# Latent attention's values taken through the latents with unsplit value weights, and the squares of x taken piece by piece

## The chip, the cores and the metric

One Trainium2 chip; the program runs on 8 of its cores at once. Core 2g + k works on tokens 64g to 64g + 63 (its "own" tokens) and on half k of the output columns; what depends on all 256 tokens (keys, values, compressed blocks) every core works out for itself, so there is no traffic between cores. The metric is the device time of the slowest core, in microseconds. Most of a core's time is spent on bringing 313 MB of float32 weights from HBM.

## The reference, cut to what matters

```
xn = rmsnorm(x, g)                                     x: 256 x 2048
cq, ckv, kr, q_nsa, ... = split(xn @ w_in)             cq, ckv: 256 x 512
cq, ckv = rmsnorm(cq), rmsnorm(ckv)
q = (cq @ mla_w_uq)        16 heads of 192
k = [(ckv @ mla_w_uk), kr] 16 heads of 128 + 64
v = (ckv @ mla_w_uv)       16 heads of 128
o_mla = softmax(rope(norm(q)) rope(norm(k))^T * scale + causal) @ v
h   = x + (sig(g_mla) * (o_mla @ w_proj_mla) + sig(g_nsa) * (o_nsa @ w_proj_nsa)) @ w_out
out = h + (silu(hn @ w_ffn_gate) * (hn @ w_ffn_up)) @ w_ffn_down,   hn = rmsnorm(h)
```

For one head the part that is changed is o = p (ckv Wv), with p the 64 x 256 probabilities of the core's own tokens; it is equal to (p ckv) Wv.

## The kernel before, in words

**Units and their order.** Each weight matrix is cut into tiles, and a tile into units of up to 1024 columns of 128 partitions (512 KB). `schedule()` writes one order of units, phase by phase; every other piece of work (evictions, transposes, softmax parts) is a Step put into that order with `sc.add(unit, delay, step)`: delay units later than the named one, with further delays for single engines. Every engine then walks its own list in that order, strictly first in, first out, and waits on semaphores. Nothing overtakes.

**Weights and their rings.** SyncE's queue issues the loads, of one or two units each, in the order of the units. A load needs a place in one of nine rooms of SBUF (`sc.rooms`), and waits (L921) until TensorE has used the unit that held the place before. Some rooms open late: the room of 5 units over `whi` opens when the last unit of `mla_uk_last` has been used, another when the last MLA pair's values are done. While latent attention runs there is room for some 13 units of 512 KB; from then on for many more.

**Split products.** A tile whose left side is `x` (all tokens) or `ckv` is multiplied in three fp32r products: ScalarE rounds the weights to a high half (`split_hi`), VectorE makes the low half (`split_lo`, L1179), and TensorE does hi*hi, hi*lo, lo*hi (L1626 to L1628) for two blocks of 128 tokens. A split is made up to 6 units ahead of the product; ScalarE waits there for the load. All other tiles are "plain": raw float32 weights (L1636), one float32 matmul per chunk of 128 rows, which the trace records as two passes. In the trace the records say f32 for both.

**Phase 0** is the projection with `w_in`. x comes in 8 pieces of 320 KB between the first 8 loads; for each piece ScalarE makes `xT_hi`, VectorE `xT_lo`, GpSimd `xS`. Then one step, `x_squares`, squares all of x on ScalarE in two instructions (L971); the row sums of these squares on TensorE (L1667) give the scale of the RMS norm. Behind it in ScalarE's queue stand the splits of the next units.

**Phase 1** is latent attention, 8 pairs of heads in 10 slots, a software pipeline. In slot s TensorE does in this order: the transposes of pair s-1's keys (`turn_km`, twice) with the transposes of pair s-2's probabilities (`turn_probs`) between them; the tile `uk` of pair s (ckv Wk, 24 products of 256 columns); the transposes of pair s-1's query (`turn_q`); the values of pair s-2 (L1791); the tile `uv` of pair s (ckv Wv, 24 products of 256 columns); the scores of pair s-1 (L1754); the two plain units of `uq` of pair s; and five units of the compression MLP (`fk`, `fv`). VectorE copies the values of `uv` out of PSUM to `v_m` (`done_uv`). ScalarE evicts keys (`done_uk`), queries, probabilities and outputs. GpSimd does the rotations, and `turn_q` of the next slot needs its `Q_m`, for which ScalarE's `done_q` stands behind the split of the next `uk`.

The values before, for pair p, with `v_m` as stationary and the turned probabilities `pT` as moving operand:

```
for j in range(2):
    for t in range(TT):
        ins = mm(OP[:, j * OWN:(j + 1) * OWN], v_m[:, job["p"] % 2, t, j, :], pT[:, t * P + j * OWN:t * P + (j + 1) * OWN],
                 start=j == 0 and t == 0, stop=t == TT - 1)
```

**Phase 2** projects the MLA outputs while NSA attention runs, and the rest (NSA projection, `w_out`, the FFN) is plain units from `w_half`, with very little other work.

Of the kernel before, what the change touches and what calls it, by code (L numbers as in the profile page):

```python
# [16 lines left out]
F32 = mybir.dt.float32  # L17
# [111 lines left out]
for _engine, _signals in {  # L129
        "act": "x_sq x_rows hi free_act comb fill_act fill_hi gn_tanh gates gate exped pt_out o_free hid_tanh ff_tanh x_hi",  # L130
        "dve": "lo free_dve fill_dve lat_ms lat_scaled shared_key k_scaled gn_sig negmax probs hid_made cmp_ms "
               "cmp_normed h_ms h_rstd x_lo x_ms gains",
        "pool": "lat_rstd k_rstd k_roped q_roped q_ready flat_made cmp_rstd h_pow x_own x_rstd",
        "pe": "used filled scored turned valued x_summed x_meant"}.items():
    for _signal in _signals.split():
        ENGINE_OF[_signal] = _engine
# [248 lines left out]
def schedule():  # L385
# [103 lines left out]
    def scores(which, p, unit, delay, **about):  # L489
# [6 lines left out]
        job["values"] = Step("values", ("valued", "o_free"), job=job)  # L496
# [32 lines left out]
    for slot in range(PAIRS + 2):  # L529
# [8 lines left out]
        if one:  # L538
            one["turn_k"].append(sc.fill(at, 0, "turn_km", "dve", pair=one, h=1))
        if slot < PAIRS:  # L540
            p = slot
            even, odd = (p % 2,), (1 - p % 2,)
# [3 lines left out]
            pr = {"p": p, "before": pairs[-1] if pairs else None}  # L546
            pairs.append(pr)
            phase1 += uk.units
        elif slot > PAIRS:
            phase1 += left[:1]  # L550
            del left[:1]
        if one:
            one["turn_q"] = sc.fill(phase1[-1], 0, "turn_q", "act", which="mla", p=one["p"], of=one["q_norm"], old=jobs[-1] if jobs else None)
        if two:
            sc.add(phase1[-1], 0, two["job"]["values"], act=D_O)
        if slot < PAIRS:
            pr["done_uk"] = sc.empty(uk, "done_uk", "act", later=UK_LATER, pair=pr)
            phase1 += uv.units
            pr["done_uv"] = sc.empty(uv, "done_uv", "dve", pair=pr)
            pr["flat"] = flats["v"]  # L560
            pr["k_norm"] = sc.add(uk.last, UK_LATER, Step("mla_k_norm", ("k_rstd", "k_scaled", "k_roped"), pair=pr, shared=shared_key), dve=1)
        elif one:
            phase1 += left[:2]
            del left[:2]
# [9 lines left out]
    mla_uk_last = uv.last  # L574
# [78 lines left out]
    x_steps = [Step("x_piece", ("x_hi", "x_lo", "x_own"), q=q) for q in range(X_PIECES)]  # L653
# [6 lines left out]
    x_squares = sc.add(phase0[X_PIECES - 2], 0, Step("x_squares", ("x_sq",)))  # L660
# [11 lines left out]
        [(4 * UNIT, (jobs[PAIRS - 1]["values"], "valued")), (3 * UNIT, (w2v.last, "used"))],  # L672
# [24 lines left out]
def build(nc, A, out):  # L697
    sc = schedule()
    LOADS, _, _ = transfers(sc)
    with ExitStack() as ctx:  # L700
# [90 lines left out]
        v_m = over("v_m", [P, 2, TT, 2, DV], F32, 11)  # L791
# [45 lines left out]
        S, TP = ps[4], ps[5]  # L837
        OPS = {"mla": ps[5][:, 2 * P:3 * P], "nsa": ps[2][:, P:2 * P]}
# [92 lines left out]
        def _(act):  # L931
# [21 lines left out]
            for s in sc.walk("act"):  # L953
# [15 lines left out]
                elif k == "x_squares":  # L969
                    for c in (slice(0, KD // 2), slice(KD // 2, KD)):  # L970
                        ins = nc.scalar.activation(x_sq[:, c, :], x_raw[:, c, :], ACT.Square)  # L971
                    ins.then_inc(sem["x_sq"], 1)
# [163 lines left out]
                elif k == "turn_probs":  # L1136
                    job = s["job"]
                    act.wait_ge(sem["turned"], s.past(s, "turned"))
                    if job["before"]:

                        act.wait_ge(sem["valued"], s.past(job["before"]["values"], "valued"))
                    if job["which"] == "mla":
                        copy(pT[:, 0:SEQ], TP[:, 0:SEQ]).then_inc(sem["pt_out"], 1)
                    else:
                        copy(pT[:, 0:4 * P], TP[:, :])
                        copy(pT[0:CROWS, 4 * P:5 * P], TPC).then_inc(sem["pt_out"], 1)
                elif k == "values":
                    job = s["job"]
                    act.wait_ge(sem["valued"], s.past(s, "valued"))
# [22 lines left out]
        def _(dve):  # L1172
# [12 lines left out]
            for s in sc.walk("dve"):  # L1185
# [86 lines left out]
                elif k == "done_uv":  # L1272
                    pr = s["pair"]
                    dve.wait_ge(sem["used"], s.past(s["tile"].last, "used"))
                    if pr["p"] >= 2:

                        dve.wait_ge(sem["valued"], s.past(pr["before"]["before"]["job"]["values"], "valued"))
                    dve.wait_ge(sem["flat_made"], s.past(pr["flat"], "flat_made"))
                    b = ps[s["tile"].banks[0]][:, :].rearrange("p (t h n) -> p t h n", t=TT, h=2)
                    nc.vector.tensor_copy(v_m[:, pr["p"] % 2, :, :, :], b).then_inc(sem["free_dve"], 1)  # L1280
# [323 lines left out]
        def _(pe):  # L1604
# [8 lines left out]
            def products(u):  # L1613
# [3 lines left out]
                for c in range(m):  # L1617
                    w_hi, w_lo = (None if w is None else w[:, c * width:(c + 1) * width] for w in (hi, lo))
                    first, last = u["first"] and c == 0, u["last"] and c == m - 1
                    if lhs in WIDE:  # L1620
                        shared = len(tile.banks) == 1
                        for t in range(TT):
# [5 lines left out]
                            ins = nc.tensor.matmul(dst, x_lo, w_hi, start=False, stop=last, skip_group_check=shared)  # L1628
                    elif lhs in ("hk", "hv"):
# [14 lines left out]
            for s in sc.walk("pe"):  # L1644
# [126 lines left out]
                elif k == "turn_probs":  # L1771
# [13 lines left out]
                    ins.then_inc(sem["turned"], 1)  # L1785
                elif k == "values":
# [5 lines left out]
                    OP = OPS[job["which"]]  # L1792
                    if job["which"] == "mla":
                        pe.wait_ge(sem["free_dve"], s.past(job["scores"]["pair"]["done_uv"], "free_dve"))
                        for j in range(2):
                            for t in range(TT):
# [103 lines left out]
```

## Time and profile before

| what | us |
|---|---|
| runs before, median of 3 | 989.43 |
| lowest and highest of them | 974.47, 1006.47 |
| profiled execution, device time | 970.94 |
| its span on the slowest core (core 6) | 969.1 |
| spans of the eight cores | 961.9 to 969.1 |

The span runs from the first to the last instruction of a core; 1.8 us of the device time lie around it. Times of rows below are microseconds from the span's start, on core 6, unless marked ns. PE is TensorE's matmuls, DVE VectorE, ACT ScalarE, POOL GpSimd, SPq the sequencer of SyncE that issues the loads. "idle before <- X" is the engine's idle time before an instruction and what ended it. A line number can be that of a helper: L933 is every ScalarE copy, L1608 every transpose, L1636 every plain product.

### The profile page before, as it was taken

To read this page: it belongs to the slowest core of one execution; us is meant where nothing else is said; L and a number is where in the kernel's file an instruction comes from. 1 tells how busy PE (TensorE), PEld (TensorE's weight loads), DVE (VectorE), ACT (ScalarE), POOL (GpSimd) and SP (SyncE) were. 2 spreads that over 40 slices of the span, in tenths; PEclk is the share of its full clock that TensorE was granted. 3 is DMA by queue.
4 is the path that set the end of the run, shared out by engine and by line. 5 is a ranking of instruction groups with operands and counts; after the bars stand their busy time and mean duration, and the time that the engine had idled before them with its cause. 6 is when DMAs were issued, how large, how long until landed. Compare 5 with 4: busy or idle time off the path is not lost.

```text
span 969.1 us, 10748 instructions; the slowest of 8 cores (961.9 to 969.1 us)
## 1 busy us (share of the span) xinstructions
PE 816.7 (84%) x4186; PEld 432.2 (45%) x4186; DVE 272.9 (28%) x548; ACT 245.0 (25%) x531; POOL 96.9 (10%) x186
## 2 busy tenths in 40 slices
PE   8899999999999999999999997666666666666665
PEld 5666677766665567676455432111111111111111
DVE  5334433433233344555343221111111101011000
ACT  5514342334333343443133211010000000000000
POOL 2100002531000424333000000000000000000000
PEclk9999999999999999999999999999999999999999
DMA  9999999999999999989999999999999999999995
GB/s 272 276 339 338 291 312 314 298 345 338 316 342 335 317 333 320 299 271 336 335 339 342 325 344 343 338 333 342 348 337 338 340 342 338 333 342 342 342 335 192
DMA packets 49901, 314.07 MB, mean 324 GB/s; under 512 B 5695, under 2 KB 5951, under 8 KB 20987
## 3 DMA queue, kind: packets, MB, share of 16 engines
q1 hardware_dynamic: 49771, 312.87, 97.0%
q8 instruction: 33, 0.54, 0.2%
q10 hardware_dynamic: 80, 0.52, 0.2%
q14 instruction: 17, 0.14, 0.1%
HBM read 313.11 MB, written 0.26 MB: 323 GB/s over the span
## 4 chain that ended last, share of the span: by engine, by line
PE 50%; DMA 43%; issue 2%; DVE 1%; ACT 1%; SPq 1%; POOLq 1%; POOL 0%; DVEq 0%; ACTq 0%
DMA more_raw<-w_half 27%; PE ps L1636 20%; DMA raw<-w_half 10%; PE ps L1626 8%; PE ps L1628 7%; PE ps L1627 7%; PE ps L1754 3%; DMA whi_raw<-w_half 3%; PE ps L1608 2%; DMA more_raw<-w_shared 2%; PE ps L1791 2%; DMA raw<-w_shared 1%; POOLq L1466 1%; SPq L916 0%; PE ps L1631 0%
## 5 line engine op out<-in xcount | busy, mean ns | idle before, releaser
L1636 PE MATMUL ps<-more_raw,hS 128*64 128x512 f32 x432 | 106.0, 612 | 59.1 <-DMA more_raw<-w_half 57.7
L1626 PE MATMUL ps<-whi,xT_hi 128*128 128x384 f32 (+2 forms) x320 | 121.3, 379 | 7.0 <-DVE wlo L1179 5.1
L1628 PE MATMUL ps<-whi,xT_lo 128*128 128x384 f32 (+2 forms) x320 | 117.1, 366 | 0.0
L933 ACT ACTIVATE tmp<-ps 64x512 f32<-64x512 f32 (+2 forms) x71 | 33.3, 469 | 305.0 <-PE ps L1636 304.5
L1179 DVE TENSOR_TENSOR wlo<-raw,whi 128x1024 fp32r<-128x1024 f32 (+2 forms) x64 | 71.1, 1133 | 73.2 <-ACT whi L933 73.0
L1636 PEld LDWEIGHTS ps<-more_raw,hS 128*64 128x64 f32 x432 | 27.6, 137 | 133.1 <-DMA more_raw<-w_half 77.9
L1627 PE MATMUL ps<-wlo,xT_hi 128*128 128x384 f32 (+2 forms) x216 | 78.7, 364 | 0.0
L1626 PEld LDWEIGHTS ps<-whi,xT_hi 128*128 128x128 f32 x320 | 60.7, 190 | 39.0 <-issue 27.5
L933 ACT ACTIVATE whi<-raw 128x1024 fp32r<-128x1024 f32 (+2 forms) x64 | 59.0, 950 | 62.5 <-DMA raw<-w_shared 62.3
L1636 PE MATMUL ps<-more_raw,xS 128*64 128x512 f32 (+2 forms) x304 | 65.6, 559 | 0.0
L1628 PEld LDWEIGHTS ps<-whi,xT_lo 128*128 128x128 f32 x320 | 60.9, 190 | 6.5
L1636 PE MATMUL ps<-raw,hS 128*64 128x512 f32 x160 | 38.7, 603 | 23.2 <-DMA raw<-w_half 21.7
L1636 PE MATMUL ps<-raw,xS 128*64 128x384 f32 (+2 forms) x240 | 49.7, 545 | 0.0
L1179 DVE TENSOR_TENSOR more_wlo<-more_raw,whi 128x1024 fp32r<-128x1024 f32 (+2 forms) x32 | 34.5, 1112 | 42.6 <-ACT whi L933 42.6
L1636 PE MATMUL ps<-more_raw,fS 128*64 128x512 f32 x120 | 29.1, 603 | 16.7 <-DMA more_raw<-w_half 16.7
L1627 PEld LDWEIGHTS ps<-wlo,xT_hi 128*128 128x128 f32 x216 | 40.9, 189 | 3.6
L1442 DVE TENSOR_TENSOR ff_g<-ps,tmp 64x512 f32<-64x512 f32 x11 | 7.5, 683 | 120.6 <-ACT tmp L933 120.6
L933 ACT ACTIVATE whi<-more_raw 128x1024 fp32r<-128x1024 f32 (+2 forms) x32 | 29.7, 971 | 45.9 <-DMA more_raw<-w_shared 45.8
L1636 PE MATMUL ps<-whi_raw,hS 128*64 128x512 f32 x112 | 27.1, 604 | 16.7 <-DMA whi_raw<-w_half 16.7
L1449 DVE TENSOR_TENSOR tmp<-ps,tmp 64x512 f32<-64x512 f32 x11 | 7.5, 682 | 112.0 <-ACT tmp L933 112.0
L1627 PE MATMUL ps<-more_wlo,xT_hi 128*128 128x512 f32 (+2 forms) x104 | 38.5, 371 | 0.0
L1626 PE MATMUL ps<-whi,ckvT_hi 128*128 128x256 f32 x128 | 37.1, 290 | 0.0
(261 smaller groups left out, 1041.4 us busy)
## 6 DMA issues: line engine op xcount, KB each, us to landing
more_raw<-w_half SPq DMA_DIRECT2D x80, 1024.0 KB, 33.8
more_raw<-w_shared SPq DMA_DIRECT2D x56, 1024.0 KB, 12.6
raw<-w_shared SPq DMA_DIRECT2D x38, 1024.0 KB, 11.8
raw<-w_half SPq DMA_DIRECT2D x27, 1024.0 KB, 33.7
raw<-w_shared SPq DMA_DIRECT2D x34, 768.0 KB, 11.4
whi_raw<-w_half SPq DMA_DIRECT2D x18, 1024.0 KB, 33.9
more_raw<-w_shared SPq DMA_DIRECT2D x22, 768.0 KB, 10.9
raw<-w_shared SPq DMA_DIRECT2D x25, 512.0 KB, 12.0
```

The source lines that it names most:

```text
L933: return nc.scalar.activation(dst, src, ACT.Copy, **kw)
L1179: nc.vector.tensor_tensor(raw_of(u, wlo), raw_of(u, raw), hi_of(u).bitcast(F32), ALU.subtract).then_inc(sem["lo"], 1)
L1442: nc.vector.tensor_tensor(ff_g[:, s["n"] % 2, :], ps[s["tile"].banks[0]][TOP, :], tmp[TOP, s["tmp"], :], ALU.add).then_inc(sem["free_dve"], 1)
L1449: nc.vector.tensor_tensor(u, ps[s["tile"].banks[0]][TOP, :], u, ALU.add)
L1466: nc.gpsimd.drain()
L1608: return nc.tensor.transpose(dst, src, ident[0:rows, 0:rows])
L1626: nc.tensor.matmul(dst, x_hi, w_hi, start=first and not (shared and t), stop=False, skip_group_check=shared)
L1627: nc.tensor.matmul(dst, x_hi, w_lo, start=False, stop=False, skip_group_check=shared)
L1628: ins = nc.tensor.matmul(dst, x_lo, w_hi, start=False, stop=last, skip_group_check=shared)
L1636: ins = nc.tensor.matmul(dst, x, w_hi, start=c0 + c < 2, stop=c0 + c >= tile.chunks - 2, skip_group_check=True)
L1754: return nc.tensor.matmul(dst, l, r, skip_group_check=True, **kw)
L1791: return nc.tensor.matmul(dst, l, r, skip_group_check=True, **kw)
```

## The change

1. The tile `uv` of pair p moves from slot p to slot p + 2, and is no longer split: its left side is now `utS`, which is not in `SPLIT`. In slots 0 and 1 there is then no `uv` tile, in slots 8 and 9 there is one.
2. A new step `latent` in slot p + 2, behind the `uk` tile: TensorE multiplies the probabilities with the normed latents `lat_kv` (8 float32 matmuls, 128 x 128 stationary, 128 moving columns) into the whole of PSUM bank 5; ScalarE copies the 512 columns to `utS`. The second `turn_km` and `turn_q` now stand behind `latent`, and then comes `uv`: 8 float32 matmuls, the raw weights as stationary (128 x 128) and 64 columns of `utS` moving, straight to the output's place in PSUM. The old values step, `v_m` and the copy `done_uv` go away.
3. `uk` always uses bank 0 and `uq` bank 1. The room over `whi` opens with the last `uk` and no longer the last `uv`; the room that waited for the last pair's "valued" now waits for "o_free".
4. The squares of x are taken in eight parts: behind `xT_hi` of piece q those of piece q - 1, and in the last piece those of 6 and 7. `x_sq` is signalled there.

```diff
@@ schedule(), the slots
-            uk = Tile("ckv", [("mla_w_uk", 2 * p * MLA_NOPE, 2 * MLA_NOPE)], RANK // P, 4, even)
-            uv = Tile("ckv", [("mla_w_uv", 2 * p * DV, 2 * DV)], RANK // P, 4, odd)
-            uq = Tile("cq", [("mla_w_uq", 2 * p * DK, 2 * DK)], RANK // P, 2, even)
+            uk = Tile("ckv", [("mla_w_uk", 2 * p * MLA_NOPE, 2 * MLA_NOPE)], RANK // P, 4, (0,))
+            uq = Tile("cq", [("mla_w_uq", 2 * p * DK, 2 * DK)], RANK // P, 2, (1,))
...
+        else:
+            phase1 += left[:1]
+            del left[:1]
+        if two:
+            sc.add(phase1[-1], 0, two["job"]["latent"])
+            for c in range(RANK // P):
+                sc.made[f"ut{two['p']}", c] = (two["job"]["latent"], "ut_out")
+        if one:
+            one["turn_k"].append(sc.fill(phase1[-1], 0, "turn_km", "dve", pair=one, h=1))
+            one["turn_q"] = sc.fill(phase1[-1], 0, "turn_q", "act", which="mla", p=one["p"], of=one["q_norm"], old=jobs[-1] if jobs else None)
...
         if two:
-            sc.add(phase1[-1], 0, two["job"]["values"], act=D_O)
...
+            uv = Tile(f"ut{two['p']}", [("mla_w_uv", 2 * two["p"] * DV, 2 * DV)], RANK // P, 4, ())
             phase1 += uv.units
-            pr["done_uv"] = sc.empty(uv, "done_uv", "dve", pair=pr)
...
+            two["uv"] = two["job"]["values"].about["uv"] = uv
+            sc.add(uv.last, 0, two["job"]["values"], act=D_O)
...
-    mla_uk_last = uv.last
+    mla_uk_last = uk.last
...
-        [(4 * UNIT, (jobs[PAIRS - 1]["values"], "valued")), (3 * UNIT, (w2v.last, "used"))],
+        [(4 * UNIT, (jobs[PAIRS - 1]["values"], "o_free")), (3 * UNIT, (w2v.last, "used"))],
@@ ScalarE
-                elif k == "x_squares":
-                    for c in (slice(0, KD // 2), slice(KD // 2, KD)):
+
+                    for c in [quarter(n) for n in range(max(s["q"] - 1, 0), s["q"] + (s["q"] == X_PIECES - 1))]:
                         ins = nc.scalar.activation(x_sq[:, c, :], x_raw[:, c, :], ACT.Square)
-                    ins.then_inc(sem["x_sq"], 1)
+                    if s["q"] == X_PIECES - 1:
+                        ins.then_inc(sem["x_sq"], 1)
...
+                elif k == "latent":
+                    job = s["job"]
+                    act.wait_ge(sem["gathered"], s.past(s, "gathered"))
+                    if job["before"]:
+
+                        act.wait_ge(sem["used"], s.past(job["before"]["values"]["uv"].last, "used"))
+                    copy(utS[:], UT.rearrange("p (c n) -> p c n", c=RANK // P)).then_inc(sem["ut_out"], 1)
@@ VectorE: the step done_uv is taken out
@@ TensorE
+                    elif lhs.startswith("ut"):
+                        for j in range(2):
+                            ins = nc.tensor.matmul(OPS["mla"][:, j * OWN:(j + 1) * OWN], w_hi[:, j * DV:(j + 1) * DV], utS[:, c0 + c, j * OWN:(j + 1) * OWN],
+                                                   start=first and j == 0, stop=last and j == 1, skip_group_check=True)
...
+                elif k == "latent":
+                    pe.wait_ge(sem["pt_out"], s.past(s["job"]["turn"], "pt_out"))
+                    for c in range(RANK // P):
+                        for t in range(TT):
+                            ins = nc.tensor.matmul(UT[:, c * P:(c + 1) * P], lat_kv[:, t, c * P:(c + 1) * P], pT[:, t * P:(t + 1) * P],
+                                                   start=t == 0, stop=t == TT - 1, skip_group_check=True)
+                    ins.then_inc(sem["gathered"], 1)
```

## Rows read from the trace of the kernel before

**Rows 1.** The page's line of GB/s, 40 slices of 24.2 us.
```profile
GB/s 272 276 339 338 291 312 314 298 345 338 316 342 335 317 333 320 299 271 336 335 339 342 325 344 343 338 333 342 348 337 338 340 342 338 333 342 342 342 335 192
```

**Rows 2.** Who waited for whom: us in total, times, longest us.
```profile
PE ps L1636 <- DMA more_raw<-w_half: 83.6, 76, 2.1
...
PE ps L1608 <- POOL Q_m L1479: 1.6, 2, 1.2
...
SPq L921 <- PE ps L1636: 512.8, 216, 12.3
```

**Rows 3.** Stretches: busy us by engine, granted clock, DMA share, GB/s.
```profile
400.00:420.00 20.00, 18.80 (x146) 12.88 (x146) 13.25 (x31) 9.36 (x25) 8.01 (x16) 1.00 0.88 295
415.00:420.00 5.00, 5.00 (x44) 3.34 (x45) 3.00 (x8) 2.55 (x12) 2.00 (x4) 1.00 0.53 167
700.00:720.00 20.00, 13.02 (x58) 3.44 (x54) 1.37 (x2) 1.70 (x3) 0.00 (x0) 1.00 1.00 339
```

**Rows 4.** Timeline of SyncE's queue, 404 to 420 us: the loads it issues.
```profile
406.01 0.48 SPq L921 DMA_DIRECT2D more_raw<-w_shared  x1
418.83 1.19 SPq L921 DMA_DIRECT2D raw<-w_shared  x2
```

**Rows 5.** Timeline of TensorE, slot 2: start, us, line, operation, tiles, shape, count.
```profile
363.04 0.64 PE L1608 MATMUL ps<-tables,km 128*96 128x128 f32 x4
...
363.74 0.60 PE L1608 MATMUL ps<-tables,km 128*96 128x128 f32 x4
364.09 0.37 PE L1626 MATMUL ps<-whi,ckvT_hi 128*128 128x256 f32 x1
...
366.98 0.38 PE L1608 MATMUL ps<-tables,Q_m 128*96 128x128 f32 x2
367.20 1.00 PE L1791 MATMUL ps<-pT,v_m 128*128 128x64 f32 x8
368.01 0.36 PE L1626 MATMUL ps<-whi,ckvT_hi 128*128 128x256 f32 x1
...
370.99 0.30 PE L1754 MATMUL ps<-masks 128*64 128x256 bf16 x2
...
377.67 0.65 PE L1608 MATMUL ps<-tables,km 128*96 128x128 f32 x4
```

**Rows 6.** Timeline of TensorE, NSA attention.
```profile
487.68 1.08 PE L1754 MATMUL ps<-kT_n,qT 96*128 96x512 f32 x2
...
491.98 1.06 PE L1791 MATMUL ps<-pT,v_n 128*128 128x128 f32 x8
492.97 0.48 PE L1791 MATMUL ps<-pT,v_c 60*128 60x128 f32 x2
```

**Rows 7.** Timeline of ScalarE, slots 0 and 1; in brackets idle before, and what ended it.
```profile
346.91 1.06 ACT L933 ACTIVATE whi<-more_raw 128x1024 fp32r<-128x1024 f32 x1 [4.16 <-DMA more_raw<-w_shared]
...
349.65 0.57 ACT L933 ACTIVATE kT_m<-ps 96x512 f32<-96x512 f32 x1
353.64 0.38 ACT L933 ACTIVATE qT<-ps 96x256 f32<-96x256 f32 x1 [3.42 <-PE ps L1608]
```

**Rows 8.** Timeline of TensorE, slot 1.
```profile
353.21 0.40 PE L1608 MATMUL ps<-tables,Q_m 128*96 128x128 f32 x2 [0.43 <-POOL Q_m L1479]
...
356.36 0.30 PE L1754 MATMUL ps<-masks 128*64 128x256 bf16 x2
```

**Rows 9.** Timeline of ScalarE, the first 60 us.
```profile
16.02 1.06 ACT L933 ACTIVATE whi<-raw 128x1024 fp32r<-128x1024 f32 x1 [0.89 <-DMA raw<-w_shared]
...
25.84 4.55 ACT L971 ACTIVATE x_sq<-x_raw 128x2560 f32<-128x2560 f32 x2
...
57.17 2.00 ACT L933 ACTIVATE whi<-more_raw 128x1024 fp32r<-128x1024 f32 x2 [9.67 <-DMA more_raw<-w_shared]
```

**Rows 10.** Timeline of TensorE, the first 60 us.
```profile
32.74 0.55 PE L1626 MATMUL ps<-whi,xT_hi 128*128 128x512 f32 x1 [2.65 <-DVE wlo L1179]
...
59.54 0.50 PE L1626 MATMUL ps<-whi,xT_hi 128*128 128x512 f32 x1 [1.97 <-DVE more_wlo L1179]
```

More of the change, by code:

```diff
@@ L495, in scores @@
         job["turn"] = Step("turn_probs", ("turned", "pt_out"), job=job)
-        job["values"] = Step("values", ("valued", "o_free"), job=job)
+        if which == "mla":
+            job["latent"] = Step("latent", ("gathered", "ut_out"), job=job)
+            job["values"] = Step("values", ("o_free",), job=job)
+            job["read"] = (job["latent"], "gathered")
+        else:
+            job["values"] = Step("values", ("valued", "o_free"), job=job)
+            job["read"] = (job["values"], "valued")
         lhs = "om" if which == "mla" else "on"
@@ L537, in schedule @@
             sc.add(at, 0, two["job"]["turn"], act=D_PT)
[L538 to L539 removed]
         if slot < PAIRS:
             p = slot
[L542 to L546 removed]
+            uk = Tile("ckv", [("mla_w_uk", 2 * p * MLA_NOPE, 2 * MLA_NOPE)], RANK // P, 4, (0,))
+            uq = Tile("cq", [("mla_w_uq", 2 * p * DK, 2 * DK)], RANK // P, 2, (1,))
+            pr = {"p": p, "before": pairs[-1] if pairs else None, "flat": flats["v"]}
             pairs.append(pr)
             phase1 += uk.units
+        else:
+            phase1 += left[:1]
[7 more added lines that the diff above has]
+            one["turn_q"] = sc.fill(phase1[-1], 0, "turn_q", "act", which="mla", p=one["p"], of=one["q_norm"], old=jobs[-1] if jobs else None)
+        if slot < PAIRS:
+            pr["done_uk"] = sc.empty(uk, "done_uk", "act", later=UK_LATER, pair=pr)
+            pr["k_norm"] = sc.add(uk.last, UK_LATER, Step("mla_k_norm", ("k_rstd", "k_scaled", "k_roped"), pair=pr, shared=shared_key), dve=1)
         elif slot > PAIRS:
@@ L651, in schedule @@
         sc.empty(t, "done_down", "own", n=n).engines["sp"] = None
-    x_steps = [Step("x_piece", ("x_hi", "x_lo", "x_own"), q=q) for q in range(X_PIECES)]
+    x_steps = [Step("x_piece", ("x_hi",) + ("x_sq",) * (q == X_PIECES - 1) + ("x_lo", "x_own"), q=q) for q in range(X_PIECES)]
     first = x_steps[:1]
@@ L790, in build @@
         kT_m = over("kT_m", [HALF, 2, 2, 2, SEQ], F32, 3)
-        v_m = over("v_m", [P, 2, TT, 2, DV], F32, 11)
+        utS = over("utS", [P, RANK // P, P], F32, 11)
         Q_m = over("Q_m", [P, DK], F32, 15)
@@ L837, in build @@
         S, TP = ps[4], ps[5]
+        UT = ps[5][:, :]
         OPS = {"mla": ps[5][:, 2 * P:3 * P], "nsa": ps[2][:, P:2 * P]}
@@ L1139, in _ @@
                     if job["before"]:
-                        act.wait_ge(sem["valued"], s.past(job["before"]["values"], "valued"))
+                        step, signal = job["before"]["read"]
+                        act.wait_ge(sem[signal], s.past(step, signal))
                     if job["which"] == "mla":
@@ L1271, in _ @@
                     ins.then_inc(sem["k_scaled"], 1)
[L1272 to L1280, printed above, removed]
                 elif k == "done_q":
```

40 lines of the change are left out of this document (13 added, 27 removed).

## The prediction

> **What bounds the kernel now.** I read the page's line of GB/s first: its 40 slices are 24.2 us each. The second half stands at 325 to 348 nearly throughout, the first half has slices far below [rows 1]. Then the waits: TensorE waits 83.6 us for one group of the `w_half` loads alone, SyncE waits 512.8 us for TensorE to give places back [rows 2]. Both at once is a pipeline whose end is set by the stream of loads, as long as that stream never runs dry: so the end is (last moment at which the load queue was held up by a missing place) + (bytes still to come) / (full rate). The stretches show where this moment lies. The full rate is 339 GB/s, seen in a late stretch where TensorE is busy 13 of 20 us. In phase 1 the 20 us from 400 have 295 GB/s with TensorE busy for 18.8 of them, and inside them are 5 us with a DMA share of 0.53 and 167 GB/s [rows 3]. SyncE's own timeline says what happened there: it issued at 406.01 and then nothing until 418.83, waiting for a place [rows 4]. After that the rooms open and I find no such hole. So TensorE's pace in phase 1 up to about 419 us sets the end; what it does later is covered by the queue of loads. All that can be won there is what three slices of the page lack, those from 363 to 436 us with 320, 299 and 271 GB/s [rows 1]: 24.2 x (19 + 40 + 68) / 339 = 9.1 us.
>
> One slot of phase 1 (slot 2) runs from 363.04 to 377.67 us, 14.63 us [rows 5]. In order, each from its start to that of the next: `turn_km` and `turn_probs` 0.70, the second `turn_km` 0.35, `uk` 2.89 (24 products), `turn_q` 0.22, values 0.81 (8 passes), `uv` 2.98 (24 products), and 6.68 for the scores, `uq` and five units of the MLP. A slot carries 512 + 512 + 768 + 5 x 512 KB = 4.46 MB, 305 GB/s at this pace. At 339 GB/s it would take 13.1 us.
>
> **The change part by part.**
>
> *Taken out of a slot (2 to 7):* `uv` 2.98 and values 0.81, together 3.79 us.
>
> *Put in:* `latent` is 8 float32 matmuls, 16 passes, of a 128 x 128 stationary and 128 moving columns. The NSA values have this form: 8 passes start at 491.98 and the next work starts at 492.97, so 0.99 / 8 = 0.124 us a pass [rows 6], 16 x 0.124 = 1.98 us. The new `uv` is 8 matmuls, 16 passes, of 128 x 128 and 64 columns, the form of the old values: 0.81 / 8 = 0.101 us a pass, 1.62 us [rows 5]. Sum 3.60, so TensorE's own work falls by 0.19 us. The change is nearly neutral for TensorE; what it takes off is one split a slot on ScalarE (1.06 us, [rows 7]) and VectorE, which no wait of this stretch shows to be short.
>
> *The new wait:* `uv` needs `utS`, a ScalarE copy of 512 columns. Such a copy of a 96 x 512 tile takes 0.57 us, and one of a query starts at 353.64, 0.03 us after the end of its transposes' record at 353.61 [rows 7, 8]. With 0.16 us for the tail of the last latent pass (a `uk` record of 0.28 us against 2.89 / 24 = 0.12 from start to start) and 0.1 us back to TensorE (an estimate, from that 0.03 and the like) the way is 0.86 us. What covers it is `turn_km` 0.35 and `turn_q` 0.22. Left 0.29 us of wait; I take 0.31. Nothing stands ahead of the copy in ScalarE's queue that is not done by then; behind it stand the query's copy, `done_uk` (some 1.6 us later in the slot than now) and the exponentials. GpSimd and VectorE, which finish the keys behind `done_uk`, still have the new `uv`, the scores, `uq` and the five units for it, 1.62 + 6.68 us. Slot: 14.63 - 0.19 + 0.31 = 14.75 us, +0.12. Bounds: -0.2 (copy covered) and +2.5 (rival B).
>
> *Slots 0 and 1* lose their `uv` and get nothing: 2 x 2.98 = 5.96 us at most. But slot 1 is tied to the loads: ScalarE waited 4.16 us for the load of the next `uk` until 346.91, and 6.3 us later, by `done_q`, VectorE and GpSimd, came `turn_q` at 353.21, for which TensorE had to wait 0.43 us [rows 7, 8]. That load has one tile of 0.52 MB fewer before it, 1.55 us at 339 GB/s, so `turn_q` starts at 351.66. It takes 0.4, and as no `uv` covers the query's copy any more, 0.5 us of wait follow: scores at 352.6 where they now start at 356.36. Shift at the start of slot 2: 3.7 us. Bounds: 3.1 (the bytes of both tiles) and 5.5.
>
> *Up to the hole at 418.83* come three slots, -3 x 0.12 = -0.4. In the stretch of 400 to 420 TensorE stands still for 1.2 us [rows 3], for GpSimd's `Q_m` [rows 2]. `turn_q` now stands 2.3 us later in the slot (`latent` and the second `turn_km` are ahead of it), so I expect this 1.2 us to go. What is late next is `turn_probs`, which needs the probabilities behind the split of the next `uk`; it has some 0.5 us of slack. Shift of the release at 418.83: 3.7 - 0.4 + 1.2 = 4.5 us.
>
> *After the hole:* slots 8 and 9 get 2 x (1.98 + 1.62) - 2 x 0.81 = 5.6 us more for TensorE, and with waits some 6.5, so at the start of NSA attention it is 1 to 2 us later than now. That costs nothing while loads of many microseconds are under way; what it costs without this cover is these 2 us. The room over `whi` opens 4.2 us earlier in slot 7 (`uk` in place of `uv`); the rate there is already near full, so at most 0.5 us.
>
> *The squares of x:* one block of 4.55 us on ScalarE from 25.84, behind which the split waits; TensorE stands still for 2.65 us until 32.74 [rows 9, 10]. In pieces it is 8 x 0.57 us, in gaps such as the 0.89 us that ScalarE waits for the load at 16.02 [rows 9]; TensorE's gap of 2.65 us goes. But at 57.17 ScalarE waits 9.67 us for a load, and TensorE 1.97 us for it until 59.54 [rows 9, 10]: the load queue has not run dry since the start, so this landing does not move, and TensorE only waits longer. Value 0, bounds -1.5 and +1.
>
> *Sum:* 970.94 - 4.5 = 966.4 us for the profiled execution (span 969.1 and 1.8 around it). The median of the runs shown is 989.43, 18.5 above it, by scatter and not by a different program; I carry that over: 989.43 - 4.5 = 984.9, rounded **985 us**. Less than 2% (19 us) is about what a measurement of this kernel cannot tell from no change.
>
> **The rivals.**
>
> *A. The advance is lost.* For: from 339 to 363 us the loads run near the full rate (333 GB/s, [rows 1]), so TensorE two tiles earlier may only wait for the splits' loads; if the burst of issues before the hole stays where it is, nothing moves. Against: the hole is a missing place, and places come from TensorE. Time: 971, on the median's scale 989.
>
> *B. Weight loads not hidden: slower.* Nearly all of the new work is passes that load a fresh 128 x 128 stationary for 64 or 128 columns. If a load did not overlap the pass before it, a pass would cost 0.101 us for the load (the old values' whole pass, the most that it can be there) and its columns on top. Two passes of 512 columns in the NSA scores take 1.08 us [rows 6], without the tail 0.92, so 128 columns are 0.115 and 64 are 0.058: `latent` 16 x 0.216 = 3.5, `uv` 16 x 0.159 = 2.5, 6.0 in place of 3.6, and the slot is 2.5 us longer. Against the first shift of 3.7 + 1.2 it decides from 1.6 us a slot on, three slots before the hole; by slot 7 it is 5 x 2.5 - 4.9 = 7.6 us late, of which the earlier room (4.2 us in slot 7) takes off some: about +5 us, 976, on the median's scale 994. The rows that have these forms say 0.124 and 0.101 with the load in them, hence little chance. The Trainium skill, TensorE: Matmul & The Clock Gate, section on packing small matmuls (what overlaps and what doesn't), says that LDWEIGHTS overlaps with matmuls in flight only when the row group differs, which full stationaries like these never do; by that rule this case would happen. The old values at 0.101 us a pass, load and 64 columns together, speak against it.
>
> *C. All holes close.* If the splits that go and the earlier `turn_q` let the queue run full from slot 1 on, all 9.1 us come back: 962, on the median's scale 980. For: each engine but TensorE is relieved. Against: steady slots carry 4.46 MB in 14.75 us, still under the full rate, so holes stay.
>
> *D. The squares alone count.* If the 2.65 us gap went through to the end, 2 to 3 us more would come, within the range.
>
> **How the numbers follow.** Forecast (3 to 7 us less) 0.5; A 0.22; B and any other wait that makes the slots longer 0.18; C 0.1. On the profiled execution these reach from 962 to 976, on the median's scale from 980 to 994. The runs shown lie 15 below and 17 above their median, so a new median of a few runs may lie anywhere between; I take 964 to 1001. No case makes 19 us by itself; for what I have not seen and for scatter I leave 0.03 to faster by over 2% and 0.05 to slower, 0.92 within 2%.
>
> **What would show each step.** Right: no `uv` products in slots 0 and 1 and slot 2 starting near 359.3; slots of 14.7 to 14.8 us; `latent` of 2.0 and `uv` of 1.6 us; a wait of 0.2 to 0.5 us ahead of `uv`; no block of 4.5 us on ScalarE at 26 us and the landing at 57 us unmoved; the last hole of the load queue near 414 us. Wrong: slots over 15.2 us; new waits at the scores or at `turn_km`; the hole still at 418 or a later one; a lower granted clock in phase 1 than 1.00; less than 335 GB/s in the late stretches, which would move the end by more than all of this.

## The result, and the profile after

| | before | after |
|---|---|---|
| median, us | 982.83 | 995.88 |
| lowest to highest, us | 974.47 to 1006.47 | 979.05 to 1023.26 |
| ratio, 95% interval | | 1.0122 [1.0067, 1.0177] |

The kernel became 1.2% slower; 985 was forecast, with the opposite sign. One thing has to be known to read what follows: with either kernel a pair of cores is often granted 0.81 of TensorE's clock for some 160 us, which makes its span about 16 us longer, so spans are compared here over cores whose mean granted clock is at least 0.985 ("full-clock cores"). The cores of the profiled execution of after:

```profile
core 0: 970.6 us, clock 0.988
...
core 2: 996.7 us, clock 0.959
...
core 6: 964.8 us, clock 0.987
```

Core 6 is read below. Slot 2 on TensorE answers to [rows 5]:

```profile
359.30 0.61 PE L1619 MATMUL ps<-tables,km 128*96 128x128 f32 x4 [0.19 <-issue]
...
363.07 1.95 PE L1805 MATMUL ps<-pT,lat_kv 128*128 128x128 f32 x16
364.85 0.60 PE L1619 MATMUL ps<-tables,km 128*96 128x128 f32 x4
365.29 0.38 PE L1619 MATMUL ps<-tables,Q_m 128*96 128x128 f32 x2
365.70 2.00 PE L1642 MATMUL ps<-utS,raw 128*128 128x64 f32 x16
367.63 0.30 PE L1769 MATMUL ps<-masks 128*64 128x256 bf16 x2
...
374.31 0.64 PE L1619 MATMUL ps<-tables,km 128*96 128x128 f32 x4
```

`latent` takes 364.85 - 363.07 = 1.78 us, 0.111 a pass (forecast 0.124); the new `uv` 367.63 - 365.70 = 1.93 us, 0.121 a pass (forecast 0.101). Together 3.71 for a forecast of 3.60. From `turn_q` at 365.29 to `uv` are 0.41 us, of which the wait for `utS` is some 0.2; ScalarE's copy stands right there:

```profile
365.05 0.60 ACT L941 ACTIVATE utS<-ps 128x512 f32<-128x512 f32 x1 [4.20 <-PE ps L1805]
365.70 0.38 ACT L941 ACTIVATE qT<-ps 96x256 f32<-96x256 f32 x1
```

This first full slot is 15.0 us long; the next ones are 14.7 and 14.8 (14.75 forecast), and slot 5, with the hole, 15.3, where this core had 16.6 before. So slots 2 to 4 are as forecast. What comes ahead of them is not. Timeline of the same core between slots 0 and 1, all engines:

```profile
342.50 1.06 ACT L941 ACTIVATE whi<-raw 128x1024 fp32r<-128x1024 f32 x1 [3.37 <-DMA raw<-w_shared]
...
343.59 1.23 DVE L1199 TENSOR_TENSOR wlo<-raw,whi 128x1024 fp32r<-128x1024 f32 x1 [7.68 <-ACT whi L941]
...
344.73 1.13 DVE L1289 SCALAR_TENSOR_TENSOR km<-km,rs_k,g_head 128x128 f32<-128x128 f32 x4
...
345.97 0.61 PE L1619 MATMUL ps<-tables,km 128*96 128x128 f32 x4 [2.83 <-issue]
```

Read from the bottom: TensorE stood still for 2.83 us ahead of `turn_km`. It needs `km`, which VectorE scales at 344.73. That scaling had to queue behind the low half of the next `uk` at 343.59, this behind ScalarE's split at 342.50, and this had waited 3.37 us for its load. With `uv` in slot 0, as before, TensorE had 24 more products to do meanwhile. The stretches, with the same columns as in [rows 3]:

```profile
340.00:360.00 20.00, 16.15 (x93) 9.54 (x89) 7.75 (x22) 7.47 (x21) 5.67 (x16) 0.91 1.00 310
400.00:420.00 20.00, 19.97 (x162) 13.91 (x158) 13.19 (x34) 8.90 (x26) 6.11 (x16) 1.00 0.78 242
415.00:420.00 5.00, 5.00 (x48) 3.15 (x43) 4.14 (x13) 1.67 (x5) 1.03 (x5) 1.00 0.74 218
700.00:720.00 20.00, 12.88 (x58) 3.55 (x56) 2.11 (x4) 2.29 (x4) 0.00 (x0) 1.00 0.99 338
```

TensorE's 1.2 us of idle time in 400 to 420 are gone (18.80 busy before, 19.97 now), the wait for `Q_m` too. But the loads run at 242 GB/s there, for 295 before, and the late stretch is unchanged. SyncE's queue, for [rows 4]:

```profile
402.99 0.44 SPq L929 DMA_DIRECT2D raw<-w_shared  x1
413.78 0.33 SPq L929 DMA_DIRECT2D more_raw<-w_shared  x1
416.15 3.08 SPq L929 DMA_DIRECT2D raw<-w_shared  x3
```

The hole is still there. By the same reading as in [rows 4], the first load issued behind the long gap, it ends at 413.78 in place of 418.83, 5.1 us earlier, near the 414 that the forecast named. But these are two executions, and in this one the core also begins phase 1 earlier: its first transposes of the compressed keys (tile `kc`) start at 318.46, in before at 321.43. So 2.1 us of the 5.1 come from phase 1, and the span is shorter by 4.3 us on this core, where the set of cores as a whole became slower. Such single differences mix two things, when a core starts phase 1 and what it does in it, so the experiments take whole sets of cores.

### The profile page after: what moved, and what is told of

Same layout as the page of the kernel before. It is cut to its first block, busy times and chain, and to the rows that moved or that the text cites. A ratio compares the mean times of both kernels' runs of the same rounds, so it can differ in the third digit from the quotient of the medians.

```text
span 996.7 us, 10722 instructions; the slowest of 8 cores (964.8 to 996.7 us)
## 1 busy us (share of the span) xinstructions
PE 842.4 (85%) x4186; PEld 447.7 (45%) x4186; DVE 259.0 (26%) x532; ACT 241.9 (24%) x537; POOL 92.1 (9%) x186
## 4 chain that ended last, share of the span: by engine, by line
PE 50%; DMA 45%; DVE 1%; issue 1%; ACT 1%; SPq 1%; DVEq 0%; ACTq 0%
PE ps L1651 19%; DMA more_raw<-w_half 19%; DMA raw<-w_half 13%; PE ps L1637 7%; DMA whi_raw<-w_half 7%; PE ps L1639 7%; PE ps L1638 7%; DMA raw<-w_shared 3%; PE ps L1769 3%; PE ps L1619 3%; DMA more_raw<-w_shared 2%; PE ps L1642 2%; PE ps L1805 1%; PE ps L1813 1%; SPq L924 0%
## 5 line engine op out<-in xcount | busy, mean ns | idle before, releaser
L1637 PE MATMUL ps<-whi,xT_hi 128*128 128x384 f32 (+2 forms) x320 | 125.5, 392 | 3.7 <-DVE wlo L1199 2.7
L1639 PE MATMUL ps<-whi,xT_lo 128*128 128x384 f32 (+2 forms) x320 | 121.4, 379 | 0.0
L1199 DVE TENSOR_TENSOR wlo<-raw,whi 128x768 fp32r<-128x768 f32 (+2 forms) x58 | 62.0, 1095 | 78.2 <-ACT whi L941 78.1
L1651 PE MATMUL ps<-raw,hS 128*64 128x512 f32 x192 | 47.5, 616 | 29.1 <-DMA raw<-w_half 29.1
L1651 PE MATMUL ps<-more_raw,xS 128*64 128x512 f32 (+2 forms) x304 | 69.4, 587 | 0.0
L941 ACT ACTIVATE whi<-raw 128x768 fp32r<-128x768 f32 (+2 forms) x58 | 52.5, 939 | 61.0 <-DMA raw<-w_shared 58.0
L1639 PEld LDWEIGHTS ps<-whi,xT_lo 128*128 128x128 f32 x320 | 64.6, 202 | 6.0
L1651 PE MATMUL ps<-raw,xS 128*64 128x384 f32 (+2 forms) x240 | 53.4, 579 | 0.0
L1651 PEld LDWEIGHTS ps<-raw,hS 128*64 128x64 f32 x192 | 12.3, 137 | 61.4 <-DMA raw<-w_half 36.8
L1651 PEld LDWEIGHTS ps<-more_raw,xS 128*64 128x64 f32 x304 | 20.1, 142 | 33.3 <-issue 33.3
## 6 DMA issues: line engine op xcount, KB each, us to landing
more_raw<-w_shared SPq DMA_DIRECT2D x49, 1024.0 KB, 14.8
```

Of the source, the lines that this page charges most:

```text
L941: return nc.scalar.activation(dst, src, ACT.Copy, **kw)
L1199: nc.vector.tensor_tensor(raw_of(u, wlo), raw_of(u, raw), hi_of(u).bitcast(F32), ALU.subtract).then_inc(sem["lo"], 1)
L1637: nc.tensor.matmul(dst, x_hi, w_hi, start=first and not (shared and t), stop=False, skip_group_check=shared)
L1651: ins = nc.tensor.matmul(dst, x, w_hi, start=c0 + c < 2, stop=c0 + c >= tile.chunks - 2, skip_group_check=True)
```

## The experiments

The mean span of the full-clock cores is the measure: its number of cores stands in brackets, and one such core scatters by 3 to 4 us, so that a mean of 40 is good to about 1 us.

| kernel | span, us |
|---|---|
| before, beside the runs below | 959.5 (163) |
| after, two runs (964.2 and 963.2) | 963.8 (44) |
| squares only | 961.0 (26) |
| latents only | 963.7 (76) |
| after, keys early | 962.8 (62) |
| latents only, keys early | 961.9 (18) |
| after, 5.3 us more on TensorE early | 968.8 (26) |
| after, 5.3 us more late | 962.7 (16) |
| after, four units earlier | 963.1 (50) |
| after, four units later | 965.3 (40) |
| before, four units earlier | 958.2 (32) |
| latents only, keys early, units earlier | 961.1 (36) |
| after, 1.05 MB fewer late | 961.1 (12) |
| after, 1.05 MB fewer early | 963.5 (42) |

So the change costs 4.3 us on a full-clock core. (On the first chip, eight cores of before, of one execution, had 965.8 and 22 of after 973.3.)

**The two parts of the change.** After once more; before with only the squares in pieces; after with only the old block of squares:

```diff
-    x_squares = x_steps[-1]
+    x_squares = sc.add(phase0[X_PIECES - 2], 0, Step("x_squares", ("x_sq",)))
```

> The changed kernel once more, as the base of this group. Theory (slots 0 and 1): VectorE scales the keys of pair 0 behind the split of the next uk, whose load is late, so TensorE stands still 3 to 4 us at the start of slot 1 and runs at half clock for 3.4 us after it; with the gap at 60 us, which the squares in pieces make longer, this gives 4 to 9 us more than before, a ratio of 1.004 to 1.009. Rival (state of the chip only): the 1.2% measured first came from the cores with a low clock, ratio 0.998 to 1.003.

> The kernel before with the squares of x in eight parts and nothing else. Theory: the gap of 2.6 us at 33 us goes, the one at 58 to 61 us grows to 3 to 8 us and half clock follows it, so the first transposes of kc come 0 to 3 us later than before and the time is 0 to 3 us longer, ratio 1.000 to 1.003. Rival (squares bring what they free): first transposes of kc 2 to 3 us earlier, ratio 0.997. Rival (squares carry the loss): ratio 1.006 or more.

> The changed kernel with the squares of x in one block as before. Theory: the stall of 3 to 4 us at the start of slot 1 is there as in the changed kernel; 1 to 5 us over the kernel before, ratio 1.001 to 1.005, and at or below the changed kernel by what the squares cost. Rival (squares carry the loss): ratio 1.000 or less.

After 964.2, squares alone 961.0, latents alone 963.7, before on that chip 959.6. The ratios of whole runs (squares 1.0012 [0.9996, 1.0029], latents 0.9936 [0.9891, 0.9981]) cannot be set beside these spans: of the pairs of cores of the latents' run 38 of 44 had the full clock, of before's 35 of 108. By full-clock cores nearly all of the loss is in the latents; the squares brought no gain and seem to cost between 0.5 us (964.2 - 963.7) and 1.4 us (961.0 - 959.6), which the scatter of these means nearly covers. Their profile shows why there is none. ScalarE in the first 60 us, after:

```profile
10.71 0.72 ACT L979 ACTIVATE x_sq<-x_raw 128x640 f32<-128x640 f32 x1
...
28.04 1.35 ACT L979 ACTIVATE x_sq<-x_raw 128x640 f32<-128x640 f32 x2
...
55.81 2.00 ACT L941 ACTIVATE whi<-more_raw 128x1024 fp32r<-128x1024 f32 x2 [9.99 <-DMA more_raw<-w_shared]
```

and TensorE:

```profile
58.18 0.50 PE L1637 MATMUL ps<-whi,xT_hi 128*128 128x512 f32 x1 [2.73 <-DVE more_wlo L1199]
```

The block of 4.55 us [rows 9] and the gap of 2.65 us at 33 us [rows 10] are gone, and TensorE waits at 58 us for 2.73 us in place of 1.97 [rows 10]. That this split starts at 55.81 here and at 57.17 in [rows 9] is no gain: on one chip, with 8 full-clock cores of each, it starts at 56.0 on average with the squares in one block (the latents' run) and at 55.5 with the pieces, where single cores differ by up to 5 us, and TensorE's idle time from 50 to 70 us is 1.0 and 3.6. What the pieces save at 33 us is waited for at 58.

**Keys early.** In slots 0 and 1 the step that scales the keys is put ahead of the split on VectorE:

```diff
-            pr["k_norm"] = sc.add(uk.last, UK_LATER, Step("mla_k_norm", ("k_rstd", "k_scaled", "k_roped"), pair=pr, shared=shared_key), dve=1)
+            pr["k_norm"] = sc.add(uk.last, UK_LATER, Step("mla_k_norm", ("k_rstd", "k_scaled", "k_roped"), pair=pr, shared=shared_key), dve=int(slot >= 2))
```

> The changed kernel, with VectorE's scaling of the keys one unit earlier in slots 0 and 1, so that it stands ahead of the split of the next uk. Theory: idle at the start of slot 1 falls from 3 to 4 us to under 1.5 us (what is left waits for the split of uk itself), slot 2 starts 1 to 3 us earlier against the first transposes of kc, the time falls by as much, 0.001 to 0.004 in the ratio. Rival (the load of the next uk binds, whatever VectorE's order): slot 2 starts at most 0.5 us earlier, ratio as in the changed kernel.

962.8 for 964.2: 1.4 us come back, ratio to before 1.0035 [1.0008, 1.0061]. The stall ahead of `turn_km` is gone, and most of it stands again one step further. Timelines of core 6, VectorE, TensorE and ScalarE:

```profile
343.40 1.42 DVE L1289 SCALAR_TENSOR_TENSOR km<-km,rs_k,g_head 128x128 f32<-128x128 f32 x4 [4.75 <-POOL rs_k L1481]
...
347.72 1.06 ACT L941 ACTIVATE whi<-raw 128x1024 fp32r<-128x1024 f32 x1 [5.85 <-DMA raw<-w_shared]
...
350.18 0.35 PE L1637 MATMUL ps<-whi,ckvT_hi 128*128 128x256 f32 x1 [2.64 <-DVE wlo L1199]
```

TensorE now waits 2.64 us at the `uk` itself, whose load ScalarE had waited 5.85 us for. Here TensorE without `uv` is ahead of the load of the next `uk`; that part of the advance could not exist. The same edit on the latents alone:

> The changed kernel with the squares in one block as before and VectorE's scaling of the keys one unit earlier in slots 0 and 1. Theory (both parts cost, and they add): on cores at full clock 1 to 3 us under the changed kernel, 961 to 963 us, still not under the kernel before, since the load of the next uk then holds TensorE in slot 1. Rival (keys early removes the whole loss): 3 us or more under the kernel before.

961.9, 1.8 us under the latents alone. Most of the loss is still there.

**TensorE's time before and behind the hole.** Before once more, and after with the matmuls of `latent` issued twice in slots 2 to 4 (5.3 us more), or three times in slot 8 and twice in slot 9 (5.3 us more):

```diff
-                    for c in range(RANK // P):
+                    for c in list(range(RANK // P)) * (1 + (s["job"]["p"] < 3)):
```

> The kernel before, unchanged, for its profile on the chip of this group. Both theories: ratio 1.000 within 0.003. The theory of a lost advance expects, on cores whose mean granted clock is 0.985 or more: from the first transposes of kc to the start of slot 2 41.5 to 42 us (the changed kernel: 38.8 to 42.9), from the last hole of the load queue to the end 546 to 549 us, the first transposes of kc 1 to 2 us earlier than in the changed kernel.

> The changed kernel with the 8 latent matmuls made twice in slots 2, 3 and 4, 3 x 1.8 = 5.3 us more of TensorE ahead of the last hole of the load queue; the result is the same. Theory (TensorE's pace up to the hole sets the end): the hole and the end come 4 to 6 us later than in the changed kernel, cores at full clock 968 to 970 us. Rival (the loads alone set the end, the hole is harmless): 0 to 1 us.

> The changed kernel with the latent matmuls made three times in slot 8 and twice in slot 9, the same 5.3 us but behind the hole. Theory: hidden by the loads under way, 0 to 1 us, cores at full clock 963 to 966 us. Rival (TensorE's work in slots 8 and 9 counts, and with it the 5.6 us that the change puts there): 4 to 6 us.

Early 968.8, 5.0 us more for 5.3; late 962.7, no more than after (963.8). Before once more had 960.2 on 8 cores, as expected, but one expectation of this run failed: 546 to 549 us were named from the hole to the end, and its four full-clock cores have 541.8 (more on this below). TensorE's time counts up to the hole and is free behind it. That half of the forecast's rule holds.

**Units moved across the hole.** If the end is the hole plus the bytes behind it, then the count of tiles used by then matters as much as the time. One MLP unit (0.88 us, 0.52 MB) more, or fewer, in each of slots 2 to 5:

```diff
-        count = CMP_A_SLOT if slot <= PAIRS else len(left)
+        count = CMP_A_SLOT + (1) * (2 <= slot <= 5) if slot <= PAIRS else len(left)
```

> The kernel after the change with one unit more of the compression MLP in each of slots 2 to 5, so that four units (4 x 0.88 us of TensorE, 4 x 0.52 MB) are done before the hole in the load stream instead of behind it. Bytes theory (the end is the moment of the hole plus what is still to be loaded over 339 GB/s): the hole comes 3.5 us later, 2.1 MB or 6.2 us fewer lie behind it, so about 2.7 us less than the kernel after the change, spans near 961.5 us on cores with the full clock. Rival (only TensorE's time up to the hole counts, the bytes still to come are the same whatever was used up before): 3.5 us more, spans near 967.7 us.

> The opposite edit: one unit fewer in each of slots 2 to 5. Bytes theory: the hole 3.5 us earlier, 6.2 us more to load behind it, 2.7 us more than the kernel after the change, spans near 967 us on cores with the full clock. Rival (TensorE's time up to the hole alone): 3.5 us less, near 960.7 us.

> The kernel before the change with one unit more in each of slots 2 to 5. Bytes theory: 2 to 2.7 us less than before, spans near 957 us on cores with the full clock. Rival (TensorE's time up to the hole alone): 3.5 us more, near 963 us.

> The values through the latents, the squares of x as before the change, the scaling of the keys of slots 0 and 1 left on ScalarE's side as in the run with the keys early, and one unit more in each of slots 2 to 5. If the three causes add up (keys early about -2 us and squares about -0.5 to -1 against the kernel after the change, units early -2.7), spans near 959 to 960 us on cores with the full clock, level with the kernel before. If the bytes behind the hole do not count, 965 us.

Four units earlier 963.1, later 965.3, between them 2.2 us where the bytes theory had 5.4 and the rival 7 the other way. Before with units earlier: 958.2 for 959.9 beside it, ratio 0.9979 [0.9960, 0.9999]; the latents with keys early and units earlier 961.1, 0.8 under the one without the units. After itself was not run beside these; its 963.8 comes from two other chips, on which before had 959.6 and 958.4. Four times the sign of the bytes theory, at a quarter to two thirds of its size, each difference by itself one to two times its own scatter (0.7 to 0.9 us). The rival, that only TensorE's time up to the hole counts, asked for 3.5 us the other way, and that is ruled out: 3.5 us more of TensorE's time ahead of the hole made no kernel slower. The four differences (0.7, 1.5, 1.7, 0.8) have a mean of 1.2 us. By the run above, 3.5 us early cost 3.5 x 5.0 / 5.3 = 3.3 us, so 2.1 MB gave back about 4.5 us, where the full rate has 6.2. The stretches of core 1 of the units earlier, 360 to 460 us:

```profile
360.00:400.00 40.00, 39.94 (x286) 27.64 (x282) 15.11 (x46) 13.81 (x42) 12.76 (x35) 1.00 0.98 328
400.00:460.00 60.00, 59.13 (x455) 41.37 (x455) 28.33 (x77) 25.18 (x81) 20.61 (x52) 1.00 0.87 293
```

The queue is nearly full up to 400 us (328 GB/s) and runs short behind it (293): part of the loss seems to be moved rather than closed. "The hole" is no single moment: here the queue runs short behind 400 us, and in other runs ahead of it too.

**Bytes alone.** After again, and after with 1.05 MB less to load, once behind and once ahead of the hole. Half of each of four tiles is left out (the other half keeps what the place held, so the values of four pairs, or the keys of two and the values of two, are not the reference's):

```diff
+                name, at = load["tile"].parts[0][:2]
+                n = size(load) // (2 if name == "mla_w_uv" and at >= 8 * DV else 1)
-                sp.dma_start(load_dst(load), src).then_inc(loaded[load.n % SLOTS], 16)
+                sp.dma_start(load_dst(load)[:, 0:n], src[:, 0:n]).then_inc(loaded[load.n % SLOTS], 16)
```

> The kernel after the change once more, as the base for the two runs beside it on the same chip: spans near 964.2 us on cores with the full clock, as in the earlier run. (Shifting four MLP units ahead of the hole gave 1.1 us less where 2.7 were expected, shifting them back 1.1 us more: the sign of the bytes theory, at less than half its size. The two runs beside this one therefore change bytes alone, with no work of TensorE moved.)

> The uv tiles of pairs 4 to 7 are loaded by half (the other half of each tile keeps what its place held, so the values of these pairs are not the reference's): 1.05 MB fewer, all of them used after the hole. Bytes theory (the end is the hole plus the bytes behind it over 339 GB/s): 3.1 us less than the kernel after the change, near 961.1 us on cores with the full clock. At the smaller price that the units suggested (4.6 us for 2.1 MB), 2.3 us less. Rival (TensorE's time up to the hole is all that counts): 0.

> The same 1.05 MB fewer, but of tiles used before the hole: the uk tiles of pairs 2 and 4 and the uv tiles of pairs 1 and 2 are loaded by half. Bytes theory: these bytes are not behind the hole, where the queue has to wait for places anyway, so 0, near 964.2 us; a little less if a slot's work was waiting for a load. Rival (the time is all the bytes over the rate, wherever they are used): 3.1 us less, as the late ones.

The base had 963.2, fewer bytes late 961.1, fewer bytes early 963.5. The same bytes are worth 2.1 us when used behind the hole and nothing (+0.3) when used ahead of it. With 12 and 16 cores the first number is good to some 2.5 us and alone doesn't exclude 0. The trace adds that "used behind" is not quite "loaded behind": one of the four halved loads (256 KB) is issued ahead of the hole's end, so 0.79 MB are missing behind it, which are 2.3 us at the full rate. The units give 4.5 / 2 = 2.2 us for 1.05 MB by another way, and all five runs have one sign. So bytes behind the hole cost. The size is less sure: 2.2 us for 1.05 MB by the units, 2.8 by these halves (2.1 x 1.05 / 0.79), 3.1 at the full rate.

## Why the prediction was wrong, by its own steps

**The rule of the end held, and its second term was left unchanged.** The prediction wrote the end as (last moment at which the queue was held up) + (bytes still to come) / (full rate), and then worked out only the first. Up to the hole in slot 5 the kernel before has used the `uv` tiles of pairs 0 to 5; after the change `uv` runs two slots later and only pairs 0 to 3 have had theirs. Two tiles, 1.05 MB, stand behind the hole instead of ahead of it, 3.1 us at 339 GB/s, and 2.2 to 2.8 by the experiments. The step on slots 0 and 1 said that they "lose their `uv` and get nothing", and took the time as won: the missing tiles came back behind the hole. This is the step that failed, and it was in the diff: the change delays the use of 0.52 MB by two slots, for each pair.

The traces show the two tiles directly. These are the loads issued ahead of the end of the hole, on core 7 of before's second profile (up to 420.1 us) and on core 3 of after's second (up to 416.1 us):

```profile
DMA packets 23717, 132.27 MB, mean 315 GB/s; under 512 B 2767, under 2 KB 3023, under 8 KB 16011
...
raw<-w_shared SPq DMA_DIRECT2D x22, 512.0 KB, 10.6
more_raw<-w_shared SPq DMA_DIRECT2D x6, 512.0 KB, 11.2
```

```profile
DMA packets 23397, 131.12 MB, mean 315 GB/s; under 512 B 2727, under 2 KB 2983, under 8 KB 15691
...
raw<-w_shared SPq DMA_DIRECT2D x18, 512.0 KB, 12.6
more_raw<-w_shared SPq DMA_DIRECT2D x8, 512.0 KB, 10.9
```

26 loads of 512 KB in place of 28; of every other size there are as many. All 12 full-clock cores of before's two profiles have issued 165 loads by then, all 16 of after's three have issued 163.

Two full-clock cores with the same columns, before (core 7 of the second profile) and after (core 3 of its second):

```profile
320.00:360.00 40.00, 39.65 (x250) 23.73 (x250) 18.30 (x28) 16.61 (x39) 19.98 (x25) 1.00 0.92 314
360.00:400.00 40.00, 39.20 (x279) 27.07 (x276) 19.48 (x49) 17.24 (x47) 13.59 (x35) 1.00 0.88 302
400.00:460.00 60.00, 58.96 (x467) 42.62 (x467) 33.03 (x84) 26.38 (x80) 21.43 (x52) 1.00 0.92 320
460.00:700.00 240.00, 200.79 (x988) 82.19 (x984) 57.34 (x148) 47.19 (x136) 1.12 (x2) 1.00 1.00 340
```

```profile
320.00:360.00 40.00, 35.40 (x202) 19.35 (x203) 12.30 (x22) 14.95 (x38) 19.00 (x25) 0.96 0.94 307
360.00:400.00 40.00, 39.91 (x298) 29.05 (x296) 15.01 (x46) 15.57 (x52) 11.13 (x36) 1.00 0.85 282
400.00:460.00 60.00, 59.14 (x466) 42.27 (x464) 28.84 (x78) 23.72 (x71) 18.99 (x51) 1.00 0.96 324
460.00:700.00 240.00, 202.99 (x1000) 84.46 (x996) 56.89 (x147) 47.68 (x137) 1.12 (x2) 0.99 1.00 339
```

These fixed stretches are only nearly the same work, as the second core starts phase 1 3.1 us earlier. From 320 to 460 us the one brings 40 x 314 + 40 x 302 + 60 x 320 = 43.8 MB, the other 43.0 MB: 0.8 MB or 2.5 us lost, most of it from 360 to 400, where TensorE is busier than before (39.91 for 39.20). The spans are 959.9 and 964.2. Where the hole ends on these cores (before, then after):

```profile
420.11 1.19 SPq L921 DMA_DIRECT2D raw<-w_shared  x2
```

```profile
416.12 0.33 SPq L929 DMA_DIRECT2D more_raw<-w_shared  x1
418.49 3.07 SPq L929 DMA_DIRECT2D raw<-w_shared  x3
```

From the first load behind the gap to the end are 539.8 us before (959.9 - 420.1) and 548.1 after (964.2 - 416.1). These are two chips, and before by itself has 548.7 us on one chip and 541.8 on another, so only means of one chip are set side by side (full-clock cores in brackets; the start is that of the turns of the compressed keys, just ahead of phase 1):

| chip of | from the start to the end of the hole, us | from there to the end, us |
|---|---|---|
| the result: before (8), after (4) | 97.5, 96.5 | 548.7, 554.0 |
| the two parts: squares only (2), after (8) | 96.7, 95.1 | 545.1, 548.5 |
| TensorE's time: before (4), latents only with keys early (4) | 96.8, 93.6 | 541.8, 547.9 |

Behind the hole are 5.3, 3.3 and 6.1 us more, where the forecast had 0. The two tiles account for 3.1 of them at the full rate, for 2.2 to 2.8 by the experiments.

**The advance of slots 0 and 1 (3.7 us, bounds 3.1 to 5.5): lost.** This is the second step that failed. From the start of the turns of the compressed keys to slot 2, before's second profile has 41.2 us and after's second 40.8; on the chip of the result it is 41.7 and 42.0. So of 3.7 us next to nothing is left at slot 2. To the end of the hole 1.0 and 1.6 us are won (the first two rows of the table) of the forecast 4.5; the forecast had 0.8 of that from slots 2 to 5, the end of the wait for `Q_m` less the longer slots, and that part came. The lower bound was no bound: it let the second `uk`'s load come early by the missing bytes, but not that TensorE would be at `turn_km` before VectorE had scaled the keys, with the split and its load ahead of that scaling in the queue. The 2.83 us of that stall, and the lower clock behind it (last section), stand against the 5.96 us of `uv` taken out. Rival A named a loss to the splits' loads, at 989 in place of 985. Putting the scaling first gave back 1.4 and 1.8 us and showed the load itself as the next wait, as A had it.

**Right:** the slot's length; `latent` and `uv` within 0.3 us each; the wait for `utS` (0.2 for 0.31); the end of the wait for `Q_m`, though other cores of before had less than 1.2 us of it; TensorE's time behind the hole is free; the landing at 57 us does not come earlier. The hole's end at 413.78 for a forecast near 414 is partly luck, as 3.0 us of it come from an earlier start of phase 1 in that execution.

**Rival B, weight loads not hidden: did not happen.** `latent` would have taken 3.5 us and takes 1.78, `uv` 2.5 and takes 1.93. The Trainium skill, TensorE: Matmul & The Clock Gate, section on what happens when a matmul is issued, says that LDWEIGHTS is pulled ahead of matmuls in flight also where it goes to the background buffer; the 0.111 us a pass agree with it. Rivals C and D did not happen either: the hole is still there, and the squares won nothing.

**What stays open.** Of 4.3 us on full-clock cores the squares are 0.5 to 1.4. Up to the hole 1.0 to 1.6 us are won, behind it 3.3 to 6.1 are lost, and of these the two tiles explain 2.2 to 3.1. What remains behind the hole, between nearly nothing and 3.9 us (6.1 - 2.2), was not traced to anything. On one chip it shows as a lower mean rate of the loads there (335.6 GB/s in before, 333.8 in the latents with keys early), on another it does not (333.5 in squares only and in after). The measured ratio is larger than these 4.3 us (its lower end is 6.6); the first chip alone has 7.5 between the two sets of cores, and no other run of before and after shares it.

No version tried with the latents beats the kernel before; before with one unit more in slots 2 to 5 is 0.2% faster, by an interval that just excludes 1.

## What to carry to other kernels

In a kernel that ends with its stream of loads, count two things at the last moment when the queue is short of places: how late it is, and how many bytes have been used by then. An edit that moves the use of a weight tile to later puts its bytes behind that moment, even where it saves time ahead of it. And where work is taken out of a pipeline's first slots, look at what each engine's queue holds there: a short step behind a split that waits for its load waits for that load too.

## What the runs showed of the hardware

After TensorE's stall between slots 0 and 1 the granted clock falls. Core 6 of after, with 2.83 us of idle time before 345.97:

```profile
340.00:345.90 5.90, 3.14 (x16) 0.81 (x12) 2.28 (x6) 2.33 (x4) 1.39 (x3) 1.00 1.02 320
345.90:349.30 3.40, 3.33 (x19) 3.36 (x20) 1.23 (x5) 0.59 (x1) 1.60 (x8) 0.61 0.99 289
349.30:352.70 3.40, 2.64 (x22) 2.36 (x23) 0.69 (x1) 0.98 (x3) 0.68 (x2) 0.89 0.96 328
```

Core 6 of before, where TensorE is busy throughout up to there:

```profile
345.90:349.30 3.40, 3.40 (x20) 1.13 (x16) 1.29 (x2) 2.33 (x4) 0.00 (x0) 1.00 1.07 363
```

It is 1.00 up to 345.9 and 0.61 in the next stretch, the mean of a part at the level of 2.4 GHz and a longer one at 1.2. The two stretches lose (1 - 0.61) x 3.4 + (1 - 0.89) x 3.4 = 1.7 us of full clock, so this idle time of 2.83 us costs more than itself. Five of the eight cores of after's second profile have such a fall there, none of before's eight. The forecast had named a clock under 1.00 in phase 1 as a sign that it was wrong.

Core 6 and core 1 of the kernel with units earlier, in one execution:

```profile
20.00:170.00 150.00, 149.51 (x653) 103.47 (x652) 58.86 (x116) 51.23 (x82) 10.95 (x17) 0.81 0.92 289
```

```profile
20.00:170.00 150.00, 144.22 (x727) 100.65 (x725) 60.71 (x119) 54.95 (x94) 11.68 (x18) 0.98 0.97 313
```

At 0.81 TensorE is busy throughout and the loads fall to 289 GB/s, and the span is 982.5 for 963.3 us. The cores of one pair show it together (6 and 7), while the other pair of that die does not (4 and 5, clock 0.992 and 0.994). The Trainium skill, TensorE: Matmul & The Clock Gate, section on seeing it yourself, tells of a limit at 13/16, 0.81, for a whole die; the ratio agrees, the extent here is a pair of cores.
